# The feed-forward of a two-block layer computed by a one-level Strassen scheme instead of plain tiled products

## The diff under test

The two products of the feed-forward are no longer interleaved by group. Each is now made by one level of Strassen's scheme (Winograd's form): both factors are cut in 2 x 2 blocks, and seven block products replace eight, with sums of blocks before and after.

First product (`pe_f1`): 8 groups g of 7 products. The x operands are made once: `B11`, `B21`, `B22` are blocks of the transposed rows, `T1` to `T4` sums of them. The weights' sums (`S1W`, `S2W` and two more) are made by DVE for each group from four blocks of 128x1024 (`dve_w1_sums`, `dve_w1_third`, `dve_w1_fourth`). Every product is 24 matmuls. ACT copies three results to SBUF, DVE adds four times and squares, and DVE and POOL make four sums of blocks of the hidden matrix (`dve_f12`, `pool_f_sums`). All seven forms of the hidden matrix go to DRAM (scratch `fz`, 512 KB each, `sp_store`).

Second product (`pe_f2`): 4 groups G of 7 products of 48 matmuls. For each, the hidden form is read back (1 MB, `sp_f`) and split in high and low (`act_a_hi`, `dve_a_lo`), and so is the weight operand (`act_b_hi`, `dve_b_lo`). The four weight blocks of a group are multiplied by the gate on POOL (`pool_gate`, 128x2048 each, 16 in all), and DVE makes four block sums (`dve_t1` to `dve_t4`). The row residual x, parked in DRAM before, is read back in eight parts, gets its affine part on POOL (two instructions each) and is added by DVE (`dve_x_part`). Results are added into `XRES` by DVE, or copied by ACT where a sum begins (`BEGINS`). The layer norm after the stage begins with the last but one product.

```diff
+        WBUF = [WOP[:, 0:2048], WOP[:, 2048:4096], WOP2[:, 0:2048]]
+        FIRST = ((B11, 0, True), (B21, 2, True), (T2, 0, False), (T1, 4, True), (T3, 0, False), (T4, 6, True), (B22, 4, False))
+        NF1, NF2 = 56, 28
+        FRAW = [slot(8)[:, 2048 * b:2048 * b + 2048] for b in range(2)]
+        ABUF, BBUF = [high_low(T2R), high_low(T4R)], [high_low(T1R), high_low(WOP)]
+        SECOND_B = (W11, TB, W21, TA, W12, W22, W21)
+        BEGINS = (0, 2, 3, 5, 6)
...
-        F1 = [(cc, fb, th) for th in range(2) for cc in range(2) for fb in range(2)]
...
-        def pe_ff():
...
-        def pool_gated(n):
-            G.wait_ge(*gt_in[2])
-            G.wait_ge(*fw_in[n][16])
-            w = chunk(FWR, 30 + n)
-            gps.tensor_tensor(w, w, GT2[:, 512 * n:512 * n + 512].unsqueeze(1).to_broadcast([128, 4, 512]),
-                              ALU.mult).then_inc(fg_ok.up(), 1)
...
+        def dve_second_half():
+            for i in range(4):
+                V.wait_ge(*t_raw[2 * i + 2])
+                dve.tensor_tensor(XRAW[:, i, 0:512], XRAW[:, i, 512:1024], XRAW[:, i, 0:512],
+                                  ALU.subtract).then_inc(t_sum.up(), 1)
+                V.wait_ge(*t_sum.last)
+                dve.tensor_tensor(T2F[:, i, :], XRAW[:, 4 + i, 512:1024], XRAW[:, i, 0:512],
+                                  ALU.subtract).then_inc(t_sum.up(), 1)
+                if i:
+                    dve_t2_low(i - 1)
+            dve_t2_low(3)
...
+        def pool_second_half():
+            for i in range(4):
+                G.wait_ge(*t_sum[2 * i + 1])
+                gps.tensor_tensor(XRAW[:, i, 512:1024], XRAW[:, 4 + i, 512:1024], XRAW[:, i, 512:1024],
+                                  ALU.subtract).then_inc(t34.up(), 1)
+                G.wait_ge(*t_sum[2 * i + 2])
+                gps.tensor_tensor(XRAW[:, 4 + i, 0:512], XRAW[:, 4 + i, 0:512], T2F[:, i, :],
+                                  ALU.subtract).then_inc(t34.up(), 1)
...
+        def dve_w1_sums(g):
+            if g == 0:
+                V.wait_ge(*wo_ev[16])
+            V.wait_ge(*w1_in[2][g + 1])
+            V.wait_ge(*w1_in[3][g + 1])
+            V.wait_ge(*w1_lo.last)
+            V.wait_ge(*w1_sum.last)
+            dve.tensor_tensor(S1W, W1RAW[2], W1RAW[3], ALU.add).then_inc(w1_sum.up(), 1)
+            V.wait_ge(*w1_sum.last)
+            V.wait_ge(*w1_in[0][g + 1])
+            dve.tensor_tensor(S2W, S1W, W1RAW[0], ALU.subtract).then_inc(w1_sum.up(), 1)
...
+        def act_copy_p1(g):
+            A.wait_ge(*f1_mm[14 * g + 2])
+            if g:
+                A.wait_ge(*f_sum[2 * g])
+                A.wait_ge(*f_sum2[2 * g - 1])
+                A.wait_ge(*f_st[0][g])
+            else:
+                A.wait_ge(*wo_ev[16])
+            act.copy(P1C, banks2(0)).then_inc(c_cp.up(), 1)
...
+        def act_copy_u2(g):
+            A.wait_ge(*f1_mm[14 * g + 6])
+            if g:
+                A.wait_ge(*f_st[4][g])
+            else:
+                A.wait_ge(*t_lo[8])
+            act.copy(U2C, banks2(0)).then_inc(c_cp.up(), 1)
...
+        def dve_f12(g):
+            V.wait_ge(*f1_mm[14 * g + 14])
+            V.wait_ge(*c_cp[3 * g + 2])
+            dve.tensor_tensor(U2C, U2C, banks2(4), ALU.add).then_inc(c_ev.up(), 1)
+            dve_square(U2C)
+            V.wait_ge(*f_sq.last)
+            if g:
+                V.wait_ge(*f_st[3][g])
+            dve.tensor_tensor(S1F, U2C, F22, ALU.add).then_inc(f_sum.up(), 1)
+            V.wait_ge(*f_sum.last)
+            if g:
+                V.wait_ge(*f_st[1][g])
+                V.wait_ge(*f_sum2[2 * g])
+            dve.tensor_tensor(S2F, S1F, P1C, ALU.subtract).then_inc(f_sum.up(), 1)
...
+        def pool_f_sums(g):
+            G.wait_ge(*f_sum[2 * g + 1])
+            gps.tensor_tensor(U2C, P1C, U2C, ALU.subtract).then_inc(f_sum2.up(), 1)
+            G.wait_ge(*f_sum[2 * g + 2])
+            if g:
+                G.wait_ge(*f_st[5][g])
+            gps.tensor_tensor(S4F, U3C, S2F, ALU.subtract).then_inc(f_sum2.up(), 1)
...
+        def pe_f1():
+            for n in range(NF1):
+                g, i = divmod(n, 7)
+                (high, low), b, start = FIRST[i]
+                wh, wl = (w1_buf(n)[:, a:a + 1024].rearrange("p (k n) -> p k n", k=4) for a in (0, 1024))
+                if n == 2:
+                    pe_ff_turn(1, TURN1)
+                P.wait_ge(*w1_lo[n + 1])
+                pe_first_free(g, i)
+                if i != 2:
+                    P.wait_ge(*(f_lo[4], f_lo[8], None, t_lo[5], t_lo[6], t_lo[7], t_lo[8])[i])
+                for fb in range(2):
+                    f_ = slice(128 * fb, 128 * fb + 128)
+                    for k in range(4):
+                        if i == 2:
+                            P.wait_ge(*t_lo[k + 1])
+                        ins = mm3(PS[:, b + fb, :], [(wh[:, k, f_], wl[:, k, f_], high[:, k, :], low[:, k, :])],
+                                  start=start and k == 0)
+                    ins.then_inc(f1_mm.up(), 1)
...
+        def act_f1():
+            act_w1_hi(1)
+            act_copy_p1(0)
+            act_second_half()
...
+        def dve_f1():
+            dve_w1_sums(0)
+            dve_w1_lo(1)
+            dve_second_half()
+            for g in range(8):
+                if g:
+                    dve_f12(g - 1)
+                dve_w1_lo(7 * g + 2)
+                if g == 0:
+                    dve_t_low(0)
+                dve_w1_third(g)
+                dve_w1_lo(7 * g + 3)
+                if g == 0:
+                    dve_t_low(1)
+                dve_f11(g)
+                dve_w1_lo(7 * g + 4)
+                if g == 0:
+                    dve_t_low(2)
+                    dve_t_low(3)
+                dve_w1_fourth(g)
+                dve_w1_lo(7 * g + 5)
+                dve_w1_lo(7 * g + 6)
+                dve_f22(g)
+                if g < 7:
+                    dve_w1_sums(g + 1)
+                    dve_w1_lo(7 * g + 7)
+                else:
+                    dve_b_lo(0)
+                dve_f21(g)
+                if g < 7:
+                    dve_w1_lo(7 * g + 8)
+                else:
+                    dve_a_lo(0)
+                    dve_t1(0)
+                    dve_t2(0)
+            dve_f12(7)
...
+        def pool_f1():
+            pool_second_half()
+            for g in range(7):
+                pool_f_sums(g)
+            pool_gate(0, 0)
+            pool_gate(0, 1)
+            pool_gate(0, 3)
+            pool_gate(0, 2)
+            pool_f_sums(7)
...
+        def act_a_hi(n):
+            operands_free(A, n, 0)
+            A.wait_ge(*f_in[n % 2][n // 2 + 1])
+            act.copy(ABUF[n % 2][0], parts4(FRAW[n % 2])).then_inc(fa_hi.up(), 1)
...
+        def act_b_hi(n):
+            operands_free(A, n, 1)
+            b_source(A, n)
+            act.copy(BBUF[n % 2][0], parts4(SECOND_B[n % 7])).then_inc(fb_hi.up(), 1)
...
+        def pool_gate(G_, b):
+            n = b % 2
+            w = parts4((W11, W12, W21, W22)[b])
+            G.wait_ge(*gt_in[2])
+            G.wait_ge(*w2_in[b][G_ + 1])
+            gps.tensor_tensor(w, w, GT2[:, 512 * n:512 * n + 512].unsqueeze(1).to_broadcast([128, 4, 512]),
+                              ALU.mult).then_inc((g11, g12, g21, g22)[b].up(), 1)
...
+        def dve_t1(G_):
+            if G_ == 0:
+                V.wait_ge(*f1_mm[98 + 10])
+            else:
+                V.wait_ge(*fb_lo[7 * G_ - 3])
+                V.wait_ge(*t2_ok[G_])
+            V.wait_ge(*g11[G_ + 1])
+            V.wait_ge(*g12[G_ + 1])
+            dve.tensor_tensor(TA, W12, W11, ALU.subtract).then_inc(t1_ok.up(), 1)
...
+        def pe_f2():
+            for n in range(NF2):
+                (ah, al), (bh, bl) = ABUF[n % 2], BBUF[n % 2]
+                P.wait_ge(*fb_lo[n + 1])
+                P.wait_ge(*fa_lo[n + 1])
+                for t in range(4):
+                    if n >= 2:
+                        P.wait_ge(*evicted(n - 2, t))
+                    else:
+                        P.wait_ge(*((c_cp[24], c_cp[24], c_ev[29], c_ev[29]), (c_ev[32], c_ev[32], c_ev[31], c_ev[31]))[n][t])
+                    t_ = slice(128 * t, 128 * t + 128)
+                    mm3(PS[:, 4 * (n % 2) + t, :], [(ah[:, k, t_], al[:, k, t_], bh[:, k, :], bl[:, k, :]) for k in range(4)],
+                        start=n % 7 in (0, 1, 3, 4)).then_inc(f2_mm.up(), 1)
...
+        def dve_f2():
+            for n in range(NF2):
+                G_, i = divmod(n, 7)
+                if n and not begun_by_copy(n - 1) and n - 1 < NF2 - 2:
+                    for part in part_of(n - 1):
+                        dve_add_up(n - 1, part)
+                if n + 1 < NF2:
+                    dve_b_lo(n + 1)
+                    dve_a_lo(n + 1)
+                if i == 0:
+                    dve_t3(G_)
+                if i == 2:
+                    dve_t4(G_)
+                if G_ < 3 and i == 5:
+                    dve_t1(G_ + 1)
```

(45 more changed lines are left out.)

615 lines of the change are left out of this document (420 added, 195 removed).

## The program it belongs to

```python
        h = x * (1.0 + sc2) + sh2                                   # x: [1024, 1024], after a layer norm
        f = jnp.square(jax.nn.relu(h @ w_ff1[l])) @ w_ff2[l]        # w_ff1: [1024, 4096], w_ff2: [4096, 1024]
        x = layer_norm(ALPHA * x + gt2 * f, ln2_g[l], ln2_b[l])
```

## Where the time went without the edit

| | us |
|---|---|
| median of 3 runs | 2844.67 |
| lowest and highest run | 2840.14 and 2848.04 |
| span of the profiled execution | 2839.2 |
| PE busy in it | 2729.8 (96%) |
| DVE busy | 1732.9 (61%) |
| ACT busy | 1294.5 (46%) |
| POOL busy | 422.6 (15%) |
| the feed-forward stage, first matmul to the first transpose of the next block | 605.34 to 1317.95 |

### One profiled run, no edit

One profiled execution on the slowest core, in us unless ns is written; L12 is line 12 of the kernel. 1 busy time (PEld: TensorE's weight loads), 2 busy tenths in 40 slices (PEclk: granted clock), 3 DMA queues, 4 the chain that ended last, 5 costly groups with the idle time before them and its releaser, 6 DMA issues.

```text
span 2839.2 us, 33884 instructions
## 1 busy us (share of the span) xinstructions
PE 2729.8 (96%) x13658; PEld 2179.1 (77%) x13658; DVE 1732.9 (61%) x2510; ACT 1294.5 (46%) x1946; POOL 422.6 (15%) x248
## 2 busy tenths in 40 slices
PE   7999999999999999998999999999999799999998
PEld 3677666778888888887788877787888688887777
DVE  5777555477444454446344426634343799999998
ACT  3531868341221111226354346524442477777775
POOL 1000450013000000014000000000000257333332
PEclk9999999999999999999999999999999899999999
DMA  8311200021111111104001130210022899999996
GB/s 320 119 60 51 108 33 1 32 73 60 57 47 45 45 60 45 45 30 140 25 1 45 60 119 16 90 34 26 1 70 96 321 358 383 389 384 382 376 378 253
DMA packets 121700, 367.39 MB, mean 129 GB/s; under 512 B 14698, under 2 KB 48776, under 8 KB 96960
## 3 DMA queue, kind: packets, MB, share of 16 engines
q1 hardware_dynamic: 105280, 335.44, 32.2%
q0 software_dynamic: 16256, 29.71, 2.9%
HBM read 360.88 MB, written 29.38 MB: 137 GB/s over the span
## 4 chain that ended last, share of the span: by engine, by line
PE 69%; DMA 12%; DVE 10%; ACT 6%; issue 2%; POOL 0%; SPq 0%; POOLq 0%; DVEq 0%; ACTq 0%
PE PS L181 64%; PE PS L192 5%; DMA MR<-in_w_e_up 4%; DMA MR<-in_w_e_gate 3%; DMA MR<-in_w_e_down 3%; DVE ML L3502 3%; ACT MH L3497 1%; DVE ST L509 1%; PE PS L643 1%; DMA XR<-in_w_e_down 1%; ACT BIG L1104 0%; DVE BIG L503 0%; DMA BC<-in_w_ada 0%; DVE XR L1871 0%; DMA BIG<-in_w_ada 0%
## 5 line engine op out<-in xcount | busy, mean ns | idle before, releaser
L3502 DVE TENSOR_TENSOR ML<-MR,MH 128x2048 fp32r<-128x2048 f32 x144 | 329.5, 2299 | 28.8 <-ACT MH L3497 28.4
L181 PE MATMUL PS<-MH,MX 128*128 128x512 f32 x1024 | 322.7, 396 | 12.0 <-DVE ML L3502 9.9
L3497 ACT CAST MH<-MR 128x2048 fp32r<-128x2048 f32 x144 | 275.3, 1914 | 92.3 <-DMA MR<-in_w_e_up 44.9
L181 PE MATMUL PS<-BIG 128*64 128x128 f32 (+12 forms) x1616 | 242.0, 348 | 16.7 <-DVE BIG L3824 5.0
L181 PEld LDWEIGHTS PS<-MH,MX 128*128 128x128 f32 x1024 | 189.8, 189 | 57.7 <-DVE ML L3502 18.1
L181 PE MATMUL PS<-FXL,FWH 128*128 128x512 f32 x544 | 212.3, 390 | 0.0
L181 PE MATMUL PS<-FWH,FHH 128*128 128x512 f32 x528 | 206.1, 390 | 5.4 <-DVE XR L1888 2.3
L181 PE MATMUL PS<-FWH,FHL 128*128 128x512 f32 x528 | 205.4, 389 | 0.0
L181 PEld LDWEIGHTS PS<-BIG 128*64 128x64 f32 (+5 forms) x1616 | 142.8, 163 | 77.9 <-issue 51.1
L181 PE MATMUL PS<-FXH,FWH 128*128 128x512 f32 x512 | 200.1, 391 | 1.1 <-DVE FWL L1743 1.1
L181 PE MATMUL PS<-ML,MX 128*128 128x512 f32 x512 | 200.5, 392 | 0.0
(11 more groups left out here) (588 smaller groups left out, 6059.5 us busy)
## 6 DMA issues: line engine op xcount, KB each, us to landing
MR<-in_w_e_gate SPq DMA_DIRECT2D x50, 1024.0 KB, 19.1
MR<-in_w_e_up SPq DMA_DIRECT2D x48, 1024.0 KB, 21.2
MR<-in_w_e_down SPq DMA_DIRECT2D x46, 1024.0 KB, 20.8
FWR<-in_w_ff SPq DMA_DIRECT2D x32, 1024.0 KB
XR<-in_w_e_down SPq DMA_DIRECT2D x18, 1024.0 KB
BC<-in_w_ada SPq DMA_DIRECT2D x32, 512.0 KB, 3.5
XR<-in_w_e_up SPq DMA_DIRECT2D x16, 1024.0 KB
XR<-in_w_e_gate SPq DMA_DIRECT2D x14, 1024.0 KB
```

Source lines behind the costliest of these rows:

```text
L181: ins = pe.matmul(o, l, r, start=(start and n == 0), stop=(stop and n == len(pairs) - 1), skip_group_check=True)
L3497: act.copy(cut_at(MH, i), raw(i)).then_inc(e.w_hi.up(), 1)
L3502: dve.tensor_tensor(cut_at(ML, i), raw(i), cut_at(MH, i).bitcast(F32), ALU.subtract).then_inc(e.w_lo.up(), 1)
```

## On the chip

Change in run time: +0.2%.

The changed kernel takes 2849.85 us (median of 20 runs, 2844.79 to 2854.55), the kernel before beside it 2844.98 us (20 runs, 2840.08 to 2848.04). The ratio is 1.002 with a 95% interval of 1.0013 to 1.0026: 4.9 us slower, a difference that is there but smaller than the 0.3% that the prediction counts as one. 384 matmuls fewer, 87 us of PE's time, bought nothing.

What follows compares the result with a forecast made beforehand. The stage was taken as bound by its number of matmuls; 608.8 + 35 + 18 + 37 + 20 + 4 = 722.8 us against 713.7, so 9.1 us more: 2853.8 us, own range 2838 to 2872, 8 in 10 from 2808 to 2877.

Steps and rivals of the forecast that it cites:

- The matmuls: Whole stage: 2688 matmuls in place of 3072 at 0.2265 us each, 87.0 us less, leaving 608.8 us.
- Rival 4: The matmul count is right, but the pace isn't 0.2265 us with operands in other places; chance under 0.02.
- The exclusion read from the earlier trace rows: A DVE operation of two SBUF inputs and a POOL operation exclude each other for a whole instruction, taking turns.
- Start, 35: Start of the first product: PE 35 us without matmuls (24 to 38), waiting for DVE and POOL sums and low parts.
- Steady part, 0: First product, groups 1 to 6: DVE and ACT work hidden by products of 5.44 us, so 0 us added.
- Rival 3: First product: POOL's sums delay the first result's buffer, 2 to 3 us per group, 20 us more, 2874; chance 0.13.
- Between, 18: Between the products: 18 us (7 to 20), from DVE waiting for gates and work before the second product's second operands.
- Second product, 37: Second product: 37 us (8 to 46) over its matmuls, as DVE and POOL lock time exceeds two groups' time.
- End, 20: End of the stage: PE waits 20 us (17 to 24) for a DVE, ACT and POOL chain of 35.1 us.
- Clock, 4: After PE's idle times in the stage: matmuls at a lower clock cost 4 us (0 to 8).
- Rival 1: The lock is light, POOL mostly running where DVE waits or reads PSUM: 44 us less, 2801; chance 0.27.
- Rival 2: DVE gets two turns for one of POOL: start 30, second product 25, 17 us off the forecast, 2837; chance 0.18.

Runs made afterwards that it cites:

- d1: The changed kernel with POOL's 16 gates and 16 affine instructions cut to 4 columns each: 2807.79 us, ratio 0.988 to the kernel before.
- p1: The changed kernel with each of POOL's 16 gates of 128x2048 issued as four instructions of 128x512: 2842.61 us.
- m3_all: The changed kernel with gates and POOL's start sums on DVE, transposes before the second product, last hidden block's square and sums later: 2814.1 us.

## Looking back

### Why the prediction was right, and where it was not

The forecast was 2853.8 us, measured are 2849.85: the right case, and the range held it. The cause named for the second product and the start is the one that the experiments show; that of the end is read from the traces alone. That the terms add up as closely as they do is in part luck, as the steps show:

- **The matmuls.** 608.8 against 609.3, at the pace of the earlier trace rows. Rival 4 is out.
- **The exclusion read from the earlier trace rows.** Right, and it carries the result: d1 takes 40 us away by stilling POOL, p1 shows that it goes by instruction. The additions from PSUM were not slowed, as the row at 1238.94 in the earlier trace rows had shown.
- **Start, 35.** Total right (34.2), with two errors that cancel. Counted from the stage's beginning, the transposes came 2.6 us later than worked out (625.32 - 605.60 against 621.3 - 604.2): after its wait the second product took 7.52 us (617.80 to 625.32) instead of 5.44, and DVE's last layer norm gained 1.1 us instead of 1.9 (it ended at 614.21). And the turns were shorter: the prediction added the two undisturbed times, 0.69 + 1.31 = 2.0 us a pair, where the rows tick at 1.7. DVE's twelve operations took 16.2 us (627.44 to 643.62), not 18.8, and the third product came 19.6 us after the transposes instead of 23.7. Of these 23.7 some 1.7 were a slip: the terms as written, 621.3 + 2 + 18.8 + 1.22, give 643.3 and not 645.
- **Steady part, 0.** Right: no wait in 52 products. Rival 3 is out.
- **Between, 18.** Measured 15.0, and not as composed. The step "the sixth and seventh products start some 6 and 8 us late" failed: the gates did begin at the place given (925.08, 17 us into the group) and DVE's operations were delayed as said, but the weight buffers ran ahead by more than that, and the last group's seventh product started on time, at 940.66. The delay came out one product later, as the 7.5 us before 953.64, which the sum did not have; the 10 us at the second operands were 7.4. m3_all, with the gates on DVE and the last hidden block's square and sums put behind, starts without the first wait and has 2.06 us at the second.
- **Second product, 37.** Measured 38.3, group by group within 2 us of the forecast, but of another make: five products behind a wait take 12.7 to 13.5 us instead of 11.04 and the rest 0.1 here and there, 10.8 us together. That leaves 27.5 for PE's waits (25.9 by their rows and the 0.16 us at each), ten less than forecast. The 16 us of each middle group were stated with no working but a lower bound of 7.6, so their coming true says nothing on the placing; that two errors of ten us cancel here is luck.
- **End, 20.** 19.8. The chain of 35.1 us from the earlier trace rows held, once its cover was gone.
- **Clock, 4.** The mis-sized term: 2.1, 2.2 and 1.7 us at the start, 1.4 at 953.64 and the 10.8 above, some 18 us of PE's busy time. At the start DVE's chain runs beside it; in the second product it took the place of waits that had been put too high. The price was read from one row, in which the slow stretch was short. That the clock is the cause shows behind the waits: the granted clock is 0.50, that is 1.2 GHz, from 971.94 to 974 and 1.00 from 977 to 985; behind the first wait of the stage it is 0.50 from 617.80 to 620 and 1.00 from 623 to 625.3..

Rival 1 (2801, lock light) was decided by the low parts' mean under 2.6 us; it was 3.0 to 4.0. d1 shows in its second product what this rival describes, no wait in its last 26 products, but its start is the changed kernel's; it came out 35 us under the kernel before, where the rival, with a lighter start too, had 44. Rival 2 (two turns of DVE for one of POOL) is out by the rows at 628.78, where they strictly alternate; the Trainium skill's "SBUF — State Buffer", section "Who interferes with whom", has the lock for a whole instruction right, and this trace adds the turns. Of the signs named, all were there but one: the gap before T2R's product was 19.6 us with the transposes in it, not over 20.
